# Two versions of the scan states, and a new order of the mLSTM scan steps, in a diffusion backbone layer

## The diff under test

The states Sst, Cst and the bf16 copy Cbf get two versions each. An update reads the current version and writes the other one, and the keys of the scheduler carry the version. In the mLSTM scan the cross product of step j + 2 is recorded right behind the update and copy of step j (before: the cross product of step j + 1 ahead of them), three PSUM banks (6, 7, 1) take the cross products in turn in place of two, and the multiply-add into m_ndall comes after the update and the copy. The sizes, the arithmetic and the number of operations stay.

```diff
-            Sst = sbt("r_Sst", [128, 2, 256], F32)
+            Sst = sbt("r_Sst", [128, 2, 2, 256], F32)
...
                     def s_update(d, s):
                         di = d * 4 + h
-                        S.op('dve', I('scalar_tensor_tensor', out=Sst[:, d, :], in0=Sst[:, d, :], scalar=gch[:, di:di + 1], in1=P[5 + s][:, 0:256],
-                                      op0=ALU.mult, op1=ALU.add), rd=[('S', d), ('P', 5 + s)] + DEC, wr=[('S', d)])
+                        cu = sver[d]
+                        S.op('dve', I('scalar_tensor_tensor', out=Sst[:, d, 1 - cu, :], in0=Sst[:, d, cu, :], scalar=gch[:, di:di + 1], in1=P[5 + s][:, 0:256],
+                                      op0=ALU.mult, op1=ALU.add), rd=[('S', d, cu), ('P', 5 + s)] + DEC, wr=[('S', d, 1 - cu)])
+                        sver[d] = 1 - cu
...
-                        S.op('act', I('activation', out=Sbst[:, n, :], in_=Sst[:, 1, :], func=AF.Copy), rd=[('S', 1)], wr=[('Sbst', n)])
+                        S.op('act', I('activation', out=Sbst[:, n, :], in_=Sst[:, 1, sver[1], :], func=AF.Copy), rd=[('S', 1, sver[1])], wr=[('Sbst', n)])
...
-                        S.op('act', I('activation', out=Sfb[s][:], in_=Sst[:, 0, :], func=AF.Copy), rd=[('S', 0)], wr=[('Sfb', s)])
+                        S.op('act', I('activation', out=Sfb[s][:], in_=Sst[:, 0, sver[0], :], func=AF.Copy), rd=[('S', 0, sver[0])], wr=[('Sfb', s)])
...
-            Cst = sbt("m_Cst", [128, 2, 130], F32)
-            Cbf = sbt("m_Cbf", [128, 2, 136], BF16)
+            Cst = sbt("m_Cst", [128, 2, 2, 130], F32)
+            Cbf = sbt("m_Cbf", [128, 2, 2, 136], BF16)
...
+                    CRB = [6, 7, 1]
+
                     def pe_cross(j):
                         d, n = steps[j]
                         t = t0 + n
-                        S.op('pe', I('matmul', out=P[6 + j % 2][:, 0:130], lhsT=qmT[:, t * 128:(t + 1) * 128], rhs=Cbf[:, d, 0:130], start=True, stop=True),
-                             rd=['qmT', ('Cbf', d)], wr=[('P', 6 + j % 2)])
+                        cb_ = CRB[j % 3]
+                        S.op('pe', I('matmul', out=P[cb_][:, 0:130], lhsT=qmT[:, t * 128:(t + 1) * 128], rhs=Cbf[:, d, cver[d], 0:130], start=True, stop=True),
+                             rd=['qmT', ('Cbf', d, cver[d])], wr=[('P', cb_)])
 
                     pe_cloc(0)
                     pe_cross(0)
+                    if ns > 1:
+                        pe_cross(1)
                     for j, (d, n) in enumerate(steps):
                         t = t0 + n
                         dh = d * 4 + h
                         if j + 1 < ns:
                             pe_cloc(j + 1)
-                            pe_cross(j + 1)
-                        S.op('dve', I('scalar_tensor_tensor', out=ndall[:, t, d, :], in0=P[6 + j % 2][:, 0:130], scalar=wint[:, t, dh:dh + 1], in1=ndall[:, t, d, :],
-                                      op0=ALU.mult, op1=ALU.add), rd=[('P', 6 + j % 2), ('nd', t, d)] + GK, wr=[('nd', t, d)])
-                        S.op('dve', I('scalar_tensor_tensor', out=Cst[:, d, :], in0=Cst[:, d, :], scalar=a1[:, t, dh:dh + 1], in1=P[4 + j % 2][:, 0:130],
-                                      op0=ALU.mult, op1=ALU.add), rd=[('P', 4 + j % 2), ('C', d)] + GK, wr=[('C', d)])
-                        S.op('act', I('activation', out=Cbf[:, d, 0:130], in_=Cst[:, d, :], func=AF.Copy), rd=[('C', d)], wr=[('Cbf', d)])
+                        cu = cver[d]
+                        S.op('dve', I('scalar_tensor_tensor', out=Cst[:, d, 1 - cu, :], in0=Cst[:, d, cu, :], scalar=a1[:, t, dh:dh + 1], in1=P[4 + j % 2][:, 0:130],
+                                      op0=ALU.mult, op1=ALU.add), rd=[('P', 4 + j % 2), ('C', d, cu)] + GK, wr=[('C', d, 1 - cu)])
+                        S.op('act', I('activation', out=Cbf[:, d, 1 - cu, 0:130], in_=Cst[:, d, 1 - cu, :], func=AF.Copy), rd=[('C', d, 1 - cu)], wr=[('Cbf', d, 1 - cu)])
+                        cver[d] = 1 - cu
+                        if j + 2 < ns:
+                            pe_cross(j + 2)
+                        cb_ = CRB[j % 3]
+                        S.op('dve', I('scalar_tensor_tensor', out=ndall[:, t, d, :], in0=P[cb_][:, 0:130], scalar=wint[:, t, dh:dh + 1], in1=ndall[:, t, d, :],
+                                      op0=ALU.mult, op1=ALU.add), rd=[('P', cb_), ('nd', t, d)] + GK, wr=[('nd', t, d)])
```

More of the change, by code:

```diff
@@ L580, in build_program @@
                     ebase = 0 if samp else 8
+                    sver = [0, 0]
                     if samp:
-                        S.dma('sp', Sst[:, 0, :], sret_d[:, h, :], wr=[('S', 0)])
-                        S.dma('sp', Sst[:, 1, :], sret_d[:, 4 + h, :], wr=[('S', 1)])
-                    else:
-                        S.op('dve', I('memset', ap=Sst[:, 0, :], constant=0.0), wr=[('S', 0)])
-                        S.op('dve', I('memset', ap=Sst[:, 1, :], constant=0.0), wr=[('S', 1)])
+                        S.dma('sp', Sst[:, 0, 0, :], sret_d[:, h, :], wr=[('S', 0, 0)])
+                        S.dma('sp', Sst[:, 1, 0, :], sret_d[:, 4 + h, :], wr=[('S', 1, 0)])
+                    else:
+                        S.op('dve', I('memset', ap=Sst[:, 0, 0, :], constant=0.0), wr=[('S', 0, 0)])
+                        S.op('dve', I('memset', ap=Sst[:, 1, 0, :], constant=0.0), wr=[('S', 1, 0)])
                     def kv_mm(t, d):
@@ L608, in build_program @@
                             pend = kv_mm(t0 + order[oi + 1], 1)
-                        S.op('act', I('activation', out=Sbst[:, n, :], in_=Sst[:, 1, :], func=AF.Copy), rd=[('S', 1)], wr=[('Sbst', n)])
+                        S.op('act', I('activation', out=Sbst[:, n, :], in_=Sst[:, 1, sver[1], :], func=AF.Copy), rd=[('S', 1, sver[1])], wr=[('Sbst', n)])
                         s_update(1, cur)
                     if not samp:
-                        S.dma('sp', osr_d[:, p_ * 8 + 4 + h, :], Sst[:, 1, :], rd=[('S', 1)], wr=[('osr', p_, 1, h)])
+                        S.dma('sp', osr_d[:, p_ * 8 + 4 + h, :], Sst[:, 1, sver[1], :], rd=[('S', 1, sver[1])], wr=[('osr', p_, 1, h)])
                     def indep(n):
@@ L646, in build_program @@
                     if not samp:
-                        S.dma('sp', osr_d[:, p_ * 8 + h, :], Sst[:, 0, :], rd=[('S', 0)], wr=[('osr', p_, 0, h)])
+                        S.dma('sp', osr_d[:, p_ * 8 + h, :], Sst[:, 0, sver[0], :], rd=[('S', 0, sver[0])], wr=[('osr', p_, 0, h)])
                     if si == 1:
@@ L865, in build_program @@
                     p_ = si - 1
+                    cver = [0, 0]
                     for d in (1, 0):
@@ L868, in build_program @@
                         if samp:
-                            S.op('dve', I('memset', ap=Cst[:, d, 129:130], constant=0.0), wr=[('C', d)])
-                            S.dma('sp', Cst[:, d, 0:129], smc_d[:, dh, :], rd=[('C', d)], wr=[('C', d)])
-                        else:
-                            S.op('dve', I('memset', ap=Cst[:, d, :], constant=0.0), wr=[('C', d)])
-                        S.op('act', I('activation', out=Cbf[:, d, 0:130], in_=Cst[:, d, :], func=AF.Copy), rd=[('C', d)], wr=[('Cbf', d)])
+                            S.op('dve', I('memset', ap=Cst[:, d, 0, 129:130], constant=0.0), wr=[('C', d, 0)])
+                            S.dma('sp', Cst[:, d, 0, 0:129], smc_d[:, dh, :], rd=[('C', d, 0)], wr=[('C', d, 0)])
+                        else:
+                            S.op('dve', I('memset', ap=Cst[:, d, 0, :], constant=0.0), wr=[('C', d, 0)])
+                        S.op('act', I('activation', out=Cbf[:, d, 0, 0:130], in_=Cst[:, d, 0, :], func=AF.Copy), rd=[('C', d, 0)], wr=[('Cbf', d, 0)])
                     ordB = [(1, n) for n in reversed(range(N))]
@@ L913, in build_program @@
                             pe_cloc(j + 1)
-                            pe_cross(j + 1)
-                        S.op('dve', I('scalar_tensor_tensor', out=ndall[:, t, d, :], in0=P[6 + j % 2][:, 0:130], scalar=wint[:, t, dh:dh + 1], in1=ndall[:, t, d, :],
-                                      op0=ALU.mult, op1=ALU.add), rd=[('P', 6 + j % 2), ('nd', t, d)] + GK, wr=[('nd', t, d)])
-                        S.op('dve', I('scalar_tensor_tensor', out=Cst[:, d, :], in0=Cst[:, d, :], scalar=a1[:, t, dh:dh + 1], in1=P[4 + j % 2][:, 0:130],
-                                      op0=ALU.mult, op1=ALU.add), rd=[('P', 4 + j % 2), ('C', d)] + GK, wr=[('C', d)])
-                        S.op('act', I('activation', out=Cbf[:, d, 0:130], in_=Cst[:, d, :], func=AF.Copy), rd=[('C', d)], wr=[('Cbf', d)])
+                        cu = cver[d]
[8 more added lines that the diff above has]
+                                      op0=ALU.mult, op1=ALU.add), rd=[('P', cb_), ('nd', t, d)] + GK, wr=[('nd', t, d)])
                     if not samp:
                         for d in range(2):
-                            S.dma('sp', osc_d[:, p_ * 8 + d * 4 + h, :], Cst[:, d, 0:129], rd=[('C', d)], wr=[('osc', p_, d * 4 + h)])
```

(1 more changed line is left out.)

## The computation

```python
# retention
s_fin, s_prev = lax.scan(lambda s, kv_n: (g_chunk * s + kv_n, s), s0, kv)   # kv = sum of k * w * v
out = intra + (q * wq) @ s_prev
# mLSTM
def step(carry, xs):
    cs, ns, ms = carry
    bl, ml, cl, nl = xs
    m_new = jnp.maximum(bl + ms, ml)
    a1 = jnp.exp(bl + ms - m_new)
    a2 = jnp.exp(ml - m_new)
    c_new = a1[..., None, None] * cs + a2[..., None, None] * cl
    n_new = a1[..., None] * ns + a2[..., None] * nl
    return (c_new, n_new, m_new), (cs, ns, ms)
num = (scores @ v) + (q @ c_prev) * w_int
```

## The kernel as it stood

| | |
|---|---|
| time before, median of 3 runs | 2204.05 us (2202.36 to 2206.7) |
| profiled execution, its own time | 2201.69 us |
| span of the slowest core in the profile | 2200.0 us |
| PE busy (matmul) | 1464.1 us, 67% |
| DVE busy | 812.2 us, 37% |
| ACT busy | 585.1 us, 27% |
| POOL busy | 118.7 us, 5% |
| r_Sst updates on DVE | 96, from 597.7 to 990.3 us |
| m_Cst updates on DVE | 96, from 1124.2 to 1510.2 us |

### Profiler output for the unedited kernel

How to read it: one execution, slowest core, us unless ns; L and a number is a source line. 1 busy time by engine, 2 the same in 40 slices (tenths; PEclk the granted TensorE clock), 3 DMA queues, 4 the chain that set the end, 5 groups by cost and what they waited for, 6 DMA issues and landing times.

```text
span 2200.0 us, 23910 instructions; the slowest of 8 cores (2196.6 to 2200.0 us)
## 1 busy us (share of the span) xinstructions
PE 1464.1 (67%) x7296; PEld 719.3 (33%) x7403; DVE 812.2 (37%) x1752; ACT 585.1 (27%) x1250; POOL 118.7 (5%) x135
## 2 busy tenths in 40 slices
PE   2589999994626272721442534342999789999986
PEld 2334444441313141411221313121444334444433
DVE  0232221224454545454345353535333332221234
ACT  0341001106423232321252424343211331001024
POOL 1000110110000000000000001010110000000000
PEclk9889999997858585855655656565999999999996
DMA  9903794560111110101111103030342504432302
GB/s 195 169 1 49 90 144 59 67 74 14 11 26 21 24 16 9 22 13 13 13 13 12 14 5 36 5 37 6 36 40 26 82 0 52 54 54 35 47 0 115
DMA packets 149069, 93.37 MB, mean 42 GB/s; under 512 B 65746, under 2 KB 145746, under 8 KB 148946
## 3 DMA queue, kind: packets, MB, share of 16 engines
q0 software_dynamic: 138288, 73.44, 27.4%
q1 hardware_dynamic: 10658, 18.40, 2.5%
HBM read 155.82 MB, written 9.45 MB: 75 GB/s over the span
## 4 chain that ended last, share of the span: by engine, by line
PE 61%; DVE 15%; ACT 10%; issue 10%; DMA 4%; DVEq 1%; ACTq 0%; SPq 0%; POOLq 0%
PE P L161 61%; DVE m_ycv L161 3%; DMA xin<-x 2%; DVE r_oall L161 1%; ACT m_ndall L161 1%; DVE r_st L161 1%; ACT m_wvst L161 1%; DVE r_Sst L161 1%; ACT L161 1%; DVE tm L161 1%; DVE m_Cst L161 1%; DVE m_ndall L161 1%; DMA adaw<-w_ada 1%; ACT sb_uT L161 1%; ACT r_Sbst L161 1%
## 5 line engine op out<-in xcount | busy, mean ns | idle before, releaser
L161 PE MATMUL P<-sb_uT,sb_ring 128*128 128x512 bf16 x2632 | 608.5, 389 | 82.6 <-ACT m_xpre L161 31.5
L161 PEld LDWEIGHTS P<-sb_uT,sb_ring 128*128 128x128 bf16 x2688 | 266.2, 100 | 417.6 <-issue 119.1
L161 PE MATMUL P<-hT,sb_ring 128*128 128x512 bf16 x1031 | 227.7, 379 | 1.4
L161 DVE TENSOR_TENSOR hT<-sa,P 128x512 bf16<-128x512 f32 x132 | 90.6, 688 | 369.1 <-PE P L161 360.9
L161 ACT ACTIVATE sa<-P 128x512 f32<-128x512 f32 x132 | 78.6, 597 | 488.3 <-PE P L161 488.3
L161 PE MATMUL P<-sb_ring,sb_uT 128*128 128x256 bf16 (+2 forms) x1232 | 192.2, 313 | 24.3 <-ACT sb_uT L161 16.5
L161 DVE SCALAR_TENSOR_TENSOR sb_xT<-P,sb_modG,sb_xT 128x512 f32<-128x512 f32 x120 | 90.1, 751 | 183.8 <-PE P L161 179.0
L161 PEld LDWEIGHTS P<-sb_ring,sb_uT 128*128 128x128 bf16 x1248 | 118.6, 104 | 77.9 <-issue 30.5
L161 PEld LDWEIGHTS P<-hT,sb_ring 128*128 128x128 bf16 x1056 | 102.7, 98 | 123.0
L161 PE MATMUL P<-sq,sb_ones_ms 128*128 128x512 f32 x192 | 99.6, 678 | 56.7 <-ACT sq L161 56.7
L161 ACT ACTIVATE sq<-sb_xT 128x512 f32<-128x512 f32 x96 | 55.8, 622 | 186.4 <-issue 64.1
(11 more groups left out here) (189 smaller groups left out, 1598.6 us busy)
## 6 DMA issues: line engine op xcount, KB each, us to landing
adaw<-w_ada POOLq DMA_DIRECT2D x18, 1024.0 KB, 17.5
sb_ring<-w_ffn POOLq DMA_DIRECT2D x16, 1024.0 KB, 15.4
sb_ring<-w_ffn POOLq DMA_DIRECT2D x16, 704.0 KB, 11.9
sb_ring<-w_in POOLq DMA_DIRECT2D x40, 256.0 KB, 4.2
xin<-x SPq DMA_DIRECT2D x12, 512.0 KB, 9.2
sb_ring<-w_ffn POOLq DMA_DIRECT2D x8, 768.0 KB, 11.5
y<-yo SPq DMA_DIRECT2D x12, 512.0 KB, 2.6
sb_ring<-w_in POOLq DMA_DIRECT2D x8, 512.0 KB, 5.8
```

The lines of the kernel that those rows point to most:

```text
L161: return lambda e: getattr(e, name)(**kw)
```

## Timing with the edit

Change in run time: -1.1%.

| | before | after |
|---|---|---|
| time, median | 2203.92 us | 2182.71 us |
| ratio to before, 95% interval | | 0.9893 [0.9879, 0.9906] |
| profiled execution, its own time | 2201.69 us | 2179.47 us |
| DVE busy | 812.2 us | 814.3 us |
| ACT busy | 585.1 us | 583.8 us |

What follows compares the result with a forecast made beforehand. The prediction took loops across DVE, ACT and PE, which no single engine fills, to bound both changed stretches. Its terms, 21 + 2 + 4 = 27 us, led from 2204 to about 2177 us; it predicted 2178, range 2166 to 2193 us.

Steps and rivals of the forecast that it cites:

- Backward passes: Retention backward pass: updates no longer wait for the old state's copy; chunk 1.09 to about 0.6 us, 21 us saved.
- the flat 0.45 us for 48 chunks: Retention backward pass: each of 48 chunks was taken to save 0.45 us, giving 21 us.
- Forward passes: Retention forward pass: held by PE and four more DVE operations, so nearly nothing, perhaps 2 us at sequence ends.
- mLSTM: mLSTM scan: update ahead of the multiply-add starts 0.14 us earlier in 48 pairs; 7 us at most, 4 taken.
- The third bank costs nothing I can see: mLSTM cross products: taking a third PSUM bank was claimed to have no visible cost.
- The way to a slower kernel: mLSTM: cross product delays local product on PE, 0.3 us at 96 steps, retention winning nothing; about 2233 us; slower: 0.03.

## Looking back

### Why the prediction was right, and where its terms were off

Forecast were 2178 us, 27 us less than before, from three terms; measured were a ratio of 0.9893 and a median of 2182.71 us. Direction, size and place were right. The main cause is the retention branch: its stretch shrank from 428.1 to 403.1 us, and with the two state versions of retention alone the kernel already took 0.9886 [0.9866, 0.9907] of the time before. In place, a state update had to wait for the ACT copy of the old state; DVE's idle time ended by that copy fell from 40.1 to 4.8 us, and the kernel gained nearly all that the branch gained, so nothing else filled the time.

- **Backward passes, forecast 21 us, measured 18.8 us.** With only the backward state in two versions, retention went from 428.1 to 409.3 us. The chunk was forecast at 0.6 us and takes 0.72. The step that failed was to count only the room that DVE needs for the update and the key scaling, and to forget that an update depends on the one before it. That one takes 0.48 us, and the next starts 0.24 us after its end, behind three semaphore waits on DVE 0.07 us apart, one of them still for a copy, though a long finished one. A backward pass of eight chunks went from 7.64 us between its first and last update to 5.43 where no key scaling was stretched (see the last section), and to 5.6 in the mean of the eight cores: 2.0 us, or 8 us in four heads. The other 10 us or so come from the starts of passes, which the flat 0.45 us for 48 chunks covered by luck. The first update of a long pass no longer waits for the first copy, which stands behind ACT's other work: it starts 0.38 us after its product in place of 1.49 on every head and core, 4.4 us in four heads. From the memset to the second update the first context sequence takes 3.8 us in place of 4.9, and the second 1.9 in place of 2.4, together 6.4 us.
- **Forward passes, forecast 2 us, measured about 4 us.** With the forward version taken away, the retention stretch was 6.1 us longer, and 1.9 us of that came back in the stretch behind it. The inner forward chunks kept 2.12 us as forecast. Missed was what follows the last update: it releases the store of the final state, the store takes about 2 us, and the memset of the next sequence waits for it. The update came 1.28 us earlier in four heads. A wait for a DMA in the chain of waits should have been followed back to what starts the DMA.
- **mLSTM, forecast 4 us, measured 1.7 us.** Forecast was that the update gains 0.14 us per pair of steps because it no longer stands behind the multiply-add. It was right that in the new order the local product on PE stands behind the cross product and closes the loop: with the two exchanged on PE, the mLSTM heads fell from 403.5 to 380.2 us, and the kernel to 0.9779 of the time before. But the sign in the long scans was wrong: two steps went from 1.65 to 1.76 us. The multiply-add that left the loop had cost 0.65 us there (it started 0.38 us behind the cross product, and the update 0.27 us behind it), and the local product that came in costs 0.64 (0.13 behind the cross product, and the update 0.51 behind it), so the exchange was worth nothing. The forecast took 0.38 us from the product to the update, read from the multiply-add. That has one semaphore wait ahead of it in the trace, and the update now has three, 0.07 us apart, which makes the 0.13 us more. The loss is the cross product's: with three banks it waits for DVE as well as for ACT; with four banks, where that second wait is covered, the loop was 1.65 us again and the stretch 4.0 us shorter. "The third bank costs nothing I can see" was wrong by this 0.1 us per two steps. What remained as a gain is at the head of each sequence, where the first update starts 0.49 us after its product in place of 0.87, and in the short scans (2.10 us from first to last update in place of 2.23). The two kernels whose mLSTM part was not changed stood at 405.7 and 406.9 us there against 405.2, so 1.7 us is hardly more than the scatter.
- **The way to a slower kernel**, that the cross product ahead of the local product on PE costs 0.3 us at each of 96 steps, had the right place and too large a price: against the old order the loop lost 0.11 us per two steps; against the order with the two products exchanged on PE, 0.67 us.

The Trainium skill's page "Perfetto Trace Analysis", section "Identifying Dependency Chains", says that an instruction that waits on several engines may have extra semaphore instructions put ahead of it. The trace agrees: the cross product of the changed kernel has two such instructions ahead of it, with four banks one, and the second costs the 0.1 us measured here.

Open: no run took one of the update's three waits away alone, so their 0.07 us each is read from the trace and not shown by an experiment. Nor was it tried whether DVE or the loop over three steps holds the scan once the two products are exchanged.

### What to carry to other kernels

A second version of a state removes a wait only if no other edge closes the same loop: write out the loop edge by edge, in-order queues included, and check which instruction stands ahead of the one that is wanted next. Here two lines exchanged on one engine, with the wait that this covered, were worth 23 us, as much as the whole change. An edge taken out of a loop gains nothing when the new order puts another of the same length in. Look also at what the last iteration releases, and at whether a rotation of buffers adds a wait that an earlier one had covered.

### What the runs showed that was not expected

A wait that is already satisfied is not free when it is the second of an instruction in a loop: 0.56 against 0.46 us from the copy to the cross product. The three waits ahead of a state update on DVE stand 0.07 us apart in the same way.

A key scaling on DVE (r_kw, bf16) takes 0.25 us, but up to 0.70 us while POOL issues a weight load. In each of the two kernels 32 of the 768 scalings on the eight cores took over 0.26 us, and each of them started 0.19 to 0.63 us after the start of one of POOL's issues of 0.88 us and ended within 0.02 us of its end. Some 40 others overlapped an issue too; they had started earlier in it, or later than 0.63 us, and were not stretched. Timeline after (the first row merges two issues):

```profile
708.54 1.75 POOL L104 DMA_DIRECT2D sb_ring<-w_in  x2 [4.08 <-DMA sb_ring<-w_in]
...
708.76 0.64 DVE L161 TENSOR_SCALAR r_kw<-r_qktok,r_wkt 128x128 bf16<-128x128 bf16 x1
...
710.10 0.48 DVE L161 SCALAR_TENSOR_TENSOR r_Sst<-r_Sst,r_gch,P 128x256 f32<-128x256 f32 x1 [0.37 <-ACT r_Sbst L161]
```

The update at 710.10 came 1.01 us after the one before, in place of 0.72. Its bracket names the copy, but that had ended at 709.36; what came last was the product behind the stretched scaling, which started at 709.55, 0.55 us before the update. In the kernel before, a scaling took 0.68 us in the same overlap, but the pace stayed at 1.09 us: the loop's slack hid it. The Trainium skill's page "SBUF — State Buffer", section "Who interferes with whom", says that this kind of DVE operation can enter modes in which it contends with GpSimd for a shared port pair, and that the one that issues second is then blocked. The stretched scalings fit that: POOL's issue had started first each time, and they ended with it. Why those that started in its first 0.18 us were spared stays open, and no run here separates the port from other causes.
